# Other row order and other partitions for the key and value loads of a hybrid decoder step

**Profile.** One profiled execution on the slowest core, in us unless ns is written; L12 is line 12 of the kernel. 1 busy time (PEld: TensorE's weight loads), 2 busy tenths in 40 slices (PEclk: granted clock), 3 DMA queues, 4 the chain that ended last, 5 costly groups with the idle time before them and its releaser, 6 DMA issues.

```text
span 1160.9 us, 20305 instructions
## 1 busy us (share of the span) xinstructions
PE 953.4 (82%) x8134; PEld 842.4 (73%) x8134; DVE 532.7 (46%) x1089; ACT 339.0 (29%) x666; POOL 100.4 (9%) x183
## 2 busy tenths in 40 slices
PE   6999999888836526246254999999999999999998
PEld 5787767666624315144142999999999999999998
DVE  4557834677634223323323465465545555432121
ACT  6446424555511101011010543432222222212121
POOL 3310101210041011011000000200000000000000
PEclk8999999999977667577675999999999999999999
DMA  7865974649123636445356745323333233033331
GB/s 227 311 221 217 332 272 146 221 169 320 38 106 96 184 120 199 158 151 194 123 183 195 278 115 140 88 78 91 90 90 90 74 89 90 18 100 96 109 94 30
DMA packets 141544, 172.52 MB, mean 149 GB/s; under 512 B 8432, under 2 KB 114320, under 8 KB 137632
## 3 DMA queue, kind: packets, MB, share of 16 engines
q1 hardware_dynamic: 131152, 149.76, 40.0%
q10 hardware_dynamic: 7040, 15.85, 3.9%
q0 software_dynamic: 3280, 5.93, 1.7%
HBM read 161.51 MB, written 43.44 MB: 177 GB/s over the span
## 4 chain that ended last, share of the span: by engine, by line
PE 58%; SPq 24%; DVE 7%; DMA 4%; issue 3%; ACT 3%; POOL 0%; ACTq 0%
PE bank L1344 37%; SPq L398 13%; PE bank L1398 8%; SPq L403 6%; PE bank L1670 4%; SPq L382 2%; SPq L416 2%; ACT buffer L779 1%; DVE buffer L1118 1%; DMA buffer<-in_state_k_dsw 1%; DMA buffer<-in_w_in 1%; PE bank L1491 1%; DMA buffer<-in_cache_k_fox 1%; DVE wqkv_split L969 1%; PE bank L1577 1%
## 5 line engine op out<-in xcount | busy, mean ns | idle before, releaser
L1344 PE MATMUL bank<-x_split,w_split 128*128 128x272 f32 x2016 | 253.6, 288 | 0.0
L1344 PEld LDWEIGHTS bank<-x_split,w_split 128*128 128x128 f32 x2016 | 253.5, 189 | 0.0
L1577 PE MATMUL bank<-buffer,buffer 128*32 128x192 f32 (+1 forms) x512 | 49.4, 558 | 170.3 <-DVE buffer L1133 168.7
L1577 PEld LDWEIGHTS bank<-buffer,buffer 128*32 128x32 f32 x512 | 22.2, 156 | 189.6 <-issue 142.1
L1133 DVE STREAM_TRANSPOSE buffer<-buffer 128x512 f32<-128x512 f32 x104 | 72.9, 706 | 170.4 <-DMA buffer<-in_cache_k_fox 117.2
L1398 PE MATMUL bank<-wqkv_split,x_split 128*128 128x512 f32 x576 | 140.8, 402 | 4.7 <-ACT buffer L642 4.2
L1091 DVE TENSOR_TENSOR w_split<-buffer,w_split 128x1024 fp32r<-128x1024 f32 x75 | 95.8, 1277 | 90.2 <-ACT w_split L725 88.0
L1344 PE MATMUL bank<-h_split,wd_split 128*128 128x272 f32 x1056 | 134.0, 288 | 0.0
L1344 PEld LDWEIGHTS bank<-h_split,wd_split 128*128 128x128 f32 x1056 | 132.7, 188 | 0.1
L1398 PEld LDWEIGHTS bank<-wqkv_split,x_split 128*128 128x128 f32 x576 | 108.8, 191 | 32.1 <-issue 6.9
L1491 PEld LDWEIGHTS bank<-x_split,w_split 128*128 128x128 f32 x720 | 101.1, 204 | 22.9 <-issue 17.9
(11 more groups left out here) (224 smaller groups left out, 1059.9 us busy)
## 6 DMA issues: line engine op xcount, KB each, us to landing
buffer<-in_cache_k_fox SPq DMA_DIRECT2D x64, 256.0 KB
buffer<-in_cache_v_fox SPq DMA_DIRECT2D x60, 256.0 KB
buffer<-in_w_in SPq DMA_DIRECT2D x12, 1024.0 KB, 6.1
buffer<-in_w_down SPq DMA_DIRECT2D x16, 704.0 KB, 4.8
buffer<-in_w_gate SPq DMA_DIRECT2D x22, 512.0 KB
buffer<-in_w_up SPq DMA_DIRECT2D x22, 512.0 KB
buffer<-in_state_k_dsw SPq DMA_DIRECT2D x40, 256.0 KB, 12.5
out<-in_state_k_dsw SPq DMA_DIRECT2D x5, 2040.0 KB, 10.9
```

Source lines behind the costliest of these rows:

```text
L1344: x = mm(banks[hf][:, 0:HALF], w(a, e), src[:, b, k, hf * HALF:(hf + 1) * HALF], start=(first and n == 0 and e == 0), stop=(last and n == ...
L1577: x = mm(bank[b % 2][32 * c:32 * c + 32, at:at + 32 * n], QR[:, b % 2, k, 2 * c + e % 2, 2 * j:2 * j + 2].rearrange("p j a q -> p (j a q)" ...
```

**Old kernel.**

| | us |
|---|---|
| median of three runs | 1161.13 (1159.93 to 1162.68) |
| the profiled execution: time | 1162.61 |
| the profiled execution: span | 1160.9 |
| PE busy | 953.4 (82%) |
| DVE busy | 532.7 (46%) |
| ACT busy | 339.0 (29%) |
| SPq L398 (key issues) on the chain that ended last | 13% of the span |
| SPq L403 (page value issues) on that chain | 6% of the span |

**Task.**

```python
def fox_sample(q, k_new, v_new, lf_new, pool_k, pool_v, pool_lf, page_table):
    DB, T, H, hd = q.shape
    kp = pool_k[page_table].reshape(DB, -1, H, hd)
    vp = pool_v[page_table].reshape(DB, -1, H, hd)
    lp = pool_lf[page_table].reshape(DB, -1, H).astype(jnp.float32)
    P = kp.shape[1]
    k_all = jnp.concatenate([kp, k_new.astype(kp.dtype)], axis=1)
    v_all = jnp.concatenate([vp, v_new.astype(vp.dtype)], axis=1)
    c = jnp.cumsum(jnp.concatenate([lp, lf_new], axis=1), axis=1).swapaxes(1, 2)
    s = jnp.einsum('bqhd,bkhd->bhqk', q, k_all).astype(jnp.float32) * SCALE
    s = s + c[:, :, P:, None] - c[:, :, None, :]
    ...
    p = jax.nn.softmax(s, axis=-1)
    return jnp.einsum('bhqk,bkhd->bqhd', p.astype(v_all.dtype), v_all)

def dsw_sample(q, k_new, v_new, buf_k, buf_v):
    ...
    out = dilated_attend(q, kb, vb, idx, valid)
    return out, kb[:, -L:], vb[:, -L:]
```

**Patch.** A key page is now fetched in its own order, row r to partition r, as one transfer of 128 rows; before, it was fetched as 4 x 32 rows, row 4i+a to partition 32a+i. The four far window tiles likewise become four blocks of 128 consecutive rows. So the values have to stand in another order too: each partition now holds rows i, 32+i, 64+i, 96+i of a page, four pieces of 2 KB, where it held four consecutive rows, one piece of 8 KB. The far window values become four loads, each to every fourth partition, in place of one, and the wait counts follow. The table of page sums and the constant table of distances are laid out for the new order.

```diff
             def key_source(b, ch, page):
                 if ch < NPG:
-                    return page_of(ck_v, page[ch]).rearrange("(i a) n -> a i n", a=4)
+                    return page_of(ck_v, page[ch])
                 if ch == NPG:
                     return near(sk_v, b)
-                return sk_v[b, 512:1024].rearrange("(i c a) n -> c a i n", c=4, a=4)[ch - NPG - 1]
+                return sk_v[b, 384 + 128 * (ch - NPG):512 + 128 * (ch - NPG)]
...
-                    sp.dma_start(dst, page_of(cv_v, page[n]).rearrange("(i a) n -> i a n", a=4)[:, a0:a1]).then_inc(values_in(b, 0), 16)
+                    sp.dma_start(dst, page_of(cv_v, page[n]).rearrange("(a i) n -> i a n", a=4)[:, a0:a1]).then_inc(values_in(b, 0), 16)
...
-                sp.dma_start(dst[:, 1:NDW], sv_v[b, 512:1024].rearrange("(p a) n -> p a n", a=4)).then_inc(values_in(b, 1), 16)
+                for c in range(4):
+                    src = sv_v[b, 512 + 128 * c:640 + 128 * c].rearrange("(a i) n -> i a n", a=4)
+                    sp.dma_start(dst[c::4, 1:NDW], src).then_inc(values_in(b, 1), 16)
...
-                    nc.scalar.copy(ncs[0:64, :, 128 * e:128 * e + 128], old.rearrange("p (n a) -> p a n", a=4)).then_inc(cc_ok, 1)
+                    nc.scalar.copy(ncs[0:64, :, 128 * e:128 * e + 128].rearrange("p a (n i) -> p a n i", i=32), old.rearrange("p (n a i) -> p a n i", a=4, i=32)).then_inc(cc_ok, 1)
...
-                    pe.wait_ge(values_in(b, k), 16 * ((NPG + 1, 3)[k] * (b + 1 if b < DB - 1 else 1) + (4 if k == 0 and b < DB - 1 else 0)))
+                    pe.wait_ge(values_in(b, k), 16 * ((NPG + 1, NDW + 1)[k] * (b + 1 if b < DB - 1 else 1) + (4 if k == 0 and b < DB - 1 else 0)))
...
-    old = np.concatenate([16 * ((32 * a + i) // 4) + i % 4] + [512 + 16 * i + 4 * d + a for d in range(4)], 1)
+    old = np.concatenate([16 * ((32 * a + i) // 4) + i % 4] + [512 + 128 * d + 32 * a + i for d in range(4)], 1)
```

**Forecast.** The prediction took the decode loop to be bound by badly spread key transfers: seven rounds saving 18 us each, 126 us, plus perhaps 6 us in the prompt's attention, other costs about nothing, gave 1030 us, range 1000 to 1072.

**Effect.** Run time went down by 13.1%.

The kernel after takes 1009.41 us (median of four runs, 1008.93 to 1009.88) against 1161.33 us before; the ratio is 0.8692, 95% interval 0.8677 to 0.8707. The profiled execution has a span of 1008.2 us, 152.7 us less than before.

What follows compares the result with a forecast made beforehand.

Steps and rivals of the forecast that it cites:

- The loop is bound by its transfers, but the queues are not full.: Decode loop: rounds of 44.62 us wait for transfers; DMA share 0.33 at 115 GB/s for keys, 0.87 at 328 for values.
- the 2.3 us worked out from 115 GB/s: Decode loop's key loads: a 256 KB key tile takes about 2.3 us, and would take 0.8 us at the values' rate.
- The strongest objection, 2 KB rows as such set the key rate, 1290 us.: Decode loop: keys gain nothing, values slow towards 115 GB/s, 19 us more in each of seven rounds; chance of slower 0.03.
- 12 tiles save 1.5 us each, 18 us a round; rounds of 27 us.: Decode loop: 128 outermost speeds 12 key tiles a round, 18 us of some 45, seven times, 126 us.
- imperfect overlap: Decode loop: 22 us of transfers and about 20 us of TensorE overlap imperfectly, so rounds of 27 us.
- The three further issues a sequence cost about nothing, off the path.: Decode loop: three further issues a sequence, like the bias copies' other layout, cost about nothing, being off the path.
- 6 us more in the prompt's attention.: Before the decode loop: the first keys and values, loaded during the prompt's attention, give perhaps 6 us more gain.

**Why the prediction was right, and where its terms were off.**

**The main cause.** The key tiles were slow because their transfers had 4 as the outermost dimension (4 blocks of 32 rows), which, by the DMA share of 0.26, some 4 of the 16 DMA engines served. With the change's key loads alone, 128 outermost, and all else as before, the kernel took 996.55 us against 1160.26: 163.7 us. With those loads alone undone it took 1172.82 us. Three shapes give the dose: tiles of 256 KB arrive every 2.64 us with 4 outermost (99 GB/s at a DMA share of 0.26, where nothing else moves) and every 1.32 us with 8 (202 GB/s at 0.53), and the kernel takes 1172.82, 1068.41 and, with 32, 1016.84 us. That last run read rows in steps of 32, so consecutive rows in memory are not the reason. In these runs keys or values stand in other rows than the work on them needs; the amount of work is the same.

The Trainium skill ("DMA: Bandwidth & Descriptors", Rules for kernel authors) states this: a transfer with an outermost dimension of c below 16 is confined to at most c of the 16 engines. The trace agrees: shares of 0.26 and 0.53 are close to 4/16 and 8/16. The same page's Specifications give about 27 GiB/s an engine; an estimate from that is 116 GB/s for four engines and 232 for eight. The 99 and 202 GB/s measured are some 25 GB/s an engine, below it.

**"The loop is bound by its transfers, but the queues are not full."** Right. The decode loop was where the time lay: 148.8 of the 152.7 us between the two profiled spans are in it. A DMA share of 0.33 at 115 GB/s beside 0.87 at 328 GB/s in the same loop was the row that told a badly spread transfer from a full memory path. The row was not one of slow tiles alone, as the prediction took it to be: a near window tile, with 32 outermost, falls into it. Without that tile the same kernel shows 0.26 and 100 GB/s, so a slow tile took 2.64 us and not the 2.3 us worked out from 115 GB/s.

**The strongest objection, 2 KB rows as such set the key rate, 1290 us.** It did not hold. The keys kept their 2 KB rows and sped up; with the values too in 2 KB pieces, but one window load in place of four, the kernel took 998.07 us, only 1.5 us more than with values in 8 KB pieces.

**"12 tiles save 1.5 us each, 18 us a round; rounds of 27 us."** The term was too small, in part because the tile was put at 2.3 us in place of 2.64. Seven rounds went from 318.2 to 169.5 us, 21.3 us each, to some 24.2 us a round. Twelve tiles of 2.64 us now cost SyncE 0.58 us each and stay under other work. The prediction set the new round by two limits, 22 us of transfers and 20 us of TensorE, and added 5 us for imperfect overlap.

**What holds the new round was missing from the forecast.** It is SyncE's own instruction stream. In one round of 24.7 us it spends 7.6 us issuing 13 key tiles, 11.1 us issuing values (397.76 to 408.88), and 5.4 us reading eight page numbers into registers (408.92 to 414.27). While SyncE reads page numbers (410 to 414.3 us) the DMA share falls to 0.57, after 1.07 in the 12 us before. Leaving the lookups of five sequences out gave 988.85 us, 20.6 us less: rounds of some 20 us at a share of 1.06, led by TensorE in one stretch and by SyncE's issues in the next. The Trainium skill ("DMA: Bandwidth & Descriptors", Issuing engines are not separate DMA queues) calls the time to issue usually small relative to the transfer; here it is not, as 29 issues, most of 0.3 to 0.6 us, and the lookups fill the round.

**"The three further issues a sequence cost about nothing, off the path."** Wrong, and the one step that failed in kind. Making the four window loads into one saved 11.3 us with the same bytes in the same pieces; the whole new value and bias arrangement costs 12.9 us. These issues were on the path even beside the slow keys, where the arrangement cost 12.6 us: SyncE waits for room in the queue while it issues keys and the first values, but from there to the next keys it runs one instruction after the other, and no key of the next round is asked for before it is through. With the slow keys, the time from the window load to the next key issue grew from 5.42 to 8.00 us, and a round from 44.62 to 47.14.

**"6 us more in the prompt's attention."** About 2 us: the loop's first key issue came at 315.04 in place of 317.01 us.

The sum of the forecast was a gain of 132 us, and 151.9 were measured: keys worth 163.7 us less 12.9 for the values, and 1.1 us between the two measurements of the kernel before (1161.33 and 1160.26). The predicted 1030 us is 2% above 1009.41. Part of that closeness is luck: the gain of the keys was put some 32 us too low and the price of the issues at nothing, and the two errors pull against each other.

**What to carry to other kernels.**

Look at a transfer's outermost dimension when a stretch shows a low DMA share and a low rate while something waits for the transfers; here a row order that let 128 stand outermost was worth 163.7 us. When a stream of waits is shortened, add up the instructions of the engine that issued them, lookups included, as a limit beside the transfers and the arithmetic. Look whether a layout change can be had without its extra issues: here one load of four pieces a partition took as long to issue as each of the four loads that it replaced. That load put the rows in other partitions than the probabilities need, and a kernel whose tables fit it was not tried. Before a rate is read from a stretch, see that only the transfers in question move in it.

**What the runs showed of the hardware.**

A transfer with 4 outermost moved 99 GB/s at a DMA share of 0.26, with 8 outermost 202 GB/s at 0.53. The length of an issue on SyncE follows the shape of the transfer more than its bytes: a 256 KB key page took 0.33 us as 128 rows and 0.54 us as 32 x 4 rows, and a 1 MB load of 128 x 4 pieces took 0.60 us, no longer than a quarter of it. Reading one page number into a register cost SyncE some 0.67 us (5.4 us for eight), more than the 0.58 us that a key tile took of its stream. And the transfers of this core reached 375 GB/s: for 12 us of a round of the kernel after, and over 21 us where the lookups were left out.
